# A two-layer streaming encoder step on eight cores: tokens split before they are normalised, and loads, splits and copies moved between engines

## The chip, the cores and the metric

The kernel runs on the 8 cores of one Trainium2 chip. Seven cores (0 to 6) run the program for the prompt, core 7 runs the one for the sample request; both are in one kernel and branch at the start. There is no exchange between the cores. The time is that of the slowest core, in microseconds (us), from a run of the whole chip.

## What is computed

Two layers. Each normalises the tokens, projects them, runs a mixer and a cross-attention into 256 memory tokens, gates, projects out, normalises again and adds. Layer 0 mixes by stick-breaking attention (12 heads of 128), layer 1 by a sliding window (24 heads of 64, 3 key heads) with a bias by distance. Cut to its core:

```python
def rmsnorm(x, g):
    y = xf * lax.rsqrt(jnp.mean(xf * xf, axis=-1, keepdims=True) + EPS)
    return (y * g)
# per layer: x <- x + rmsnorm(W_out @ (concat(mixer, mem_attention) * silu(z)), post_norm)
# [q, k, v | mem_q | z] = W_in @ rmsnorm(x, pre_norm)
# mem k, v = W_mem_kv @ rmsnorm(mem, mem_norm)
def sb_attend(q, k, v, q_pos, k_pos):          # layer 0
    z = einsum('bqhd,bkhd->bhqk', q, k) * SB_HD ** -0.5
    log_1m = where(k_pos < q_pos, log_sigmoid(-z), 0)
    suffix = cumsum(log_1m, reverse=True) - log_1m
    return where(k_pos < q_pos, exp(log_sigmoid(z) + suffix), 0) @ v
```

Everything is 32-bit. A product is exact enough only if both factors are split into a rounded part (hi) and its rest (lo); each product is then three: hi·hi, hi·lo and lo·hi.

## The kernel before

**Staging.** A prompt core holds 512 token columns (K side) of which it computes 192 (Q side). The weights of layer 0 and of the first part of layer 1 come as 88 tiles of 512 KB, numbered in the order of use: 0 to 7 keys and values of the memory (0 to 3 mk, 4 to 7 mv), 8 to 15 values of heads 0 to 7 (v), 16 to 19 gates of the memory (zm), 20 to 23 memory queries (qm), 24 the first key, 25 to 28 more values, 29 the first query, then from 28+3h on the tiles of head h (key, query, gate), 64 to 79 out-projection, 80 to 87 memory of layer 1. The rest of layer 1 is loaded raw, as 26 pieces of 1 MB, into space that the tokens and the ring leave free.

**The ring.** SyncE (SP) issues nearly all loads in one program order. Tiles go round a ring of 6 slots; the load of tile w waits until TensorE is done with tile w-6. On each tile ScalarE makes `w_hi` (L1155) and GpSimd (POOL) makes `w_lo` = tile minus `w_hi` (L685); for the tiles in `vector_lo` VectorE (DVE) makes it instead (L1433). In the heads, POOL waits with the first of a head's three tiles for `carry_lo` of the head (L1613). TensorE (PE) waits in `weights(w)` for `w_lo`. All its matmuls are recorded at one helper line, L704, its transposes at L707. Core 7 has no lo parts and a ring of 12.

**Tokens.** Memory: ScalarE writes `mh_hi` = memory times gain, rounded (L1173), DVE its rest `mh_lo` (L1394); the inverse root comes later, when keys and values are evacuated. Tokens, before: squares `x_sq` (ScalarE), sums (`sum_x`, DVE L1403 to L1406), a matmul with ones, Ln and Exp for the inverse root into the bank, then `scale_block` (DVE L1417), the rounding `prompt_h` (ScalarE L1211) and its rest (`rest_block`, DVE L1425), all by blocks of 128 token columns.

**Evacuation.** The projections go through four banks in turn. Values are copied (L1493), keys copied (L1526), and z, q, zm and qm, which hold the hi·hi + lo·hi part and the hi·lo part side by side in a bank, are scaled and added by `add_halves` (L1515, L1516). The gate then needs ScalarE's exp (L1275) and DVE's L1534 to L1536.

**The bias of layer 1.** A small product makes `bias_rows` (24 rows of 255); SP writes it to DRAM (L616) and then, in 12 pieces of 96 KB (L622, DRAM to DRAM, one per pair of heads), spreads it to `bias_full`, which is loaded whole ahead of layer 1. Which loads the pieces stand between is set by a `divmod` on the tile's number.

**Out-projection of layer 0** (`y`): 8 tiles of output rows m, each with 2 weight tiles. Per m, before: DVE copies one half, adds the other (L1645, L1646), splits two weight tiles (L1433), sums squares; at m = 4 it also makes the rest of layer 1's memory (L1394). ScalarE squares, splits, and rounds the memory. Layer 1's attention runs units whose steps are put in order by a list (s scores, n normalise, t turn, v values).

## Time and profile before

| | us |
|---|---|
| median of 3 runs (480.49 to 533.22) | 480.96 |
| the profiled execution | 480.64 |
| its span on the slowest core (core 1) | 479.0 |
| the fastest prompt core (core 0) / the sample core (core 7) | 467.3 / 461.6 |

On core 1: PE is busy 437.8 us (91%), DVE 277.8 (58%), ScalarE 182.7 (38%), POOL 152.9 (32%). The chain of work that ended last runs 75% through PE, 10% through DVE, 5% through DMA. The DMA engines are 54% busy over the span with 86.27 MB moved. To read it: the busy time of PE says that most of the span is matmuls that must be done; what a change can take is in the gaps between them and in stretches at the lower clock.

### The profile page before, as it was taken

How to read it: one execution, taken by the hardware profiler on the slowest of the kernel's cores; microseconds unless marked ns; L12 is line 12 of the kernel's file. 1: busy time of each engine (PE TensorE's matmuls, PEld its weight loads, DVE VectorE, ACT ScalarE, POOL GpSimd, SP SyncE). 2: the span in 40 equal slices, each digit the busy share in tenths (PEclk: the TensorE clock that was granted, in tenths of full speed). 3: DMA queues.
4: the chain of work that ended last, by engine and by line, in shares of the span. 5: the costliest groups of instructions: out<-in, count | busy, mean ns of one | idle time of the engine just before them, and what ended most of it. 6: DMA issues, size and time to landing. Idle time of an engine off the chain costs nothing.

```text
span 479.0 us, 8611 instructions; the slowest of 8 cores (461.6 to 479.0 us)
## 1 busy us (share of the span) xinstructions
PE 437.8 (91%) x3066; PEld 397.3 (83%) x3066; DVE 277.8 (58%) x513; ACT 182.7 (38%) x291; POOL 152.9 (32%) x68
## 2 busy tenths in 40 slices
PE   0897999994999999999999999999998899989992
PEld 0786999994899989999999999999998898655661
DVE  1869831131288367866676787768778831465412
ACT  3663411113534145455334545543574300043400
POOL 0443374325743255445555434552000000000000
PEclk9998999995999999999999999999999999999996
DMA  6987222265702164346543333335866999999801
GB/s 160 302 270 186 103 91 89 89 169 157 261 20 97 47 217 144 111 181 225 180 139 104 132 98 96 123 135 169 321 216 221 336 325 346 284 360 346 324 1 28
DMA packets 28556, 86.27 MB, mean 180 GB/s; under 512 B 5348, under 2 KB 8476, under 8 KB 28380
## 3 DMA queue, kind: packets, MB, share of 16 engines
q1 hardware_dynamic: 26780, 85.26, 54.3%
q10 hardware_dynamic: 1728, 0.39, 0.4%
q8 instruction: 27, 0.44, 0.4%
q14 instruction: 21, 0.17, 0.1%
HBM read 82.18 MB, written 4.64 MB: 181 GB/s over the span
## 4 chain that ended last, share of the span: by engine, by line
PE 75%; DVE 10%; DMA 5%; issue 3%; ACT 3%; SPq 1%; POOL 0%; DVEq 0%; ACTq 0%; POOLq 0%
PE ps L704 74%; DMA prompt_w_in<-weights 4%; DVE prompt_w_lo L1433 2%; PE ps L707 1%; DMA prompt_mem_tok<-mem 1%; DVE prompt_mh_lo L1394 1%; ACT prompt_prob L1341 1%; ACT prompt_w_hi L1155 1%; DVE prompt_x_sq L1405 1%; DVE prompt_bias L1714 1%; DVE prompt_yT L1381 1%; DVE prompt_carry L1605 1%; POOL prompt_w_lo L685 0%; DVE prompt_stat L1771 0%; ACT prompt_prob L1224 0%
## 5 line engine op out<-in xcount | busy, mean ns | idle before, releaser
L685 POOL TENSOR_TENSOR prompt_w_lo<-prompt_w_in,prompt_w_hi 128x1024 fp32r<-128x1024 f32 x64 | 152.7, 2410 | 176.3 <-ACT prompt_w_hi L1155 99.0
L704 PE MATMUL ps<-prompt_h,prompt_w_hi 128*128 128x384 f32 (+1 forms) x448 | 137.6, 379 | 6.1 <-POOL prompt_w_lo L685 6.1
L1155 ACT ACTIVATE prompt_w_hi<-prompt_w_in 128x1024 fp32r<-128x1024 f32 x88 | 90.9, 1051 | 69.8 <-DMA prompt_w_in<-weights 69.7
L704 PE MATMUL ps<-prompt_h,prompt_w_lo 128*128 128x192 f32 (+1 forms) x352 | 102.8, 292 | 0.0
L704 PEld LDWEIGHTS ps<-prompt_h,prompt_w_hi 128*128 128x128 f32 x448 | 84.9, 192 | 13.6 <-issue 6.3
L704 PEld LDWEIGHTS ps<-prompt_h,prompt_w_lo 128*128 128x128 f32 x352 | 68.5, 195 | 4.2
L704 PE MATMUL ps<-prompt_w_hi,prompt_h 128*128 128x256 f32 x384 | 70.0, 284 | 1.0 <-DVE prompt_mem_v L1462 1.0
L704 PEld LDWEIGHTS ps<-prompt_w_hi,prompt_h 128*128 128x128 f32 x384 | 60.1, 192 | 1.5 <-issue 1.5
L704 PE MATMUL ps<-prompt_w_lo,prompt_h 128*128 128x256 f32 x192 | 54.3, 283 | 0.0
L704 PEld LDWEIGHTS ps<-prompt_w_lo,prompt_h 128*128 128x128 f32 x192 | 36.8, 192 | 0.0
L704 PE MATMUL ps<-prompt_u,prompt_w_hi 128*128 128x384 f32 x128 | 36.8, 360 | 0.0
L704 PE MATMUL ps<-prompt_w,prompt_h 128*64 128x256 f32 (+4 forms) x320 | 35.7, 358 | 0.0
L1433 DVE TENSOR_TENSOR prompt_w_lo<-prompt_w_in,prompt_w_hi 128x1024 fp32r<-128x1024 f32 x24 | 32.2, 1363 | 4.3 <-ACT prompt_w_hi L1155 3.7
L704 PEld LDWEIGHTS ps<-prompt_w,prompt_h 128*64 128x64 f32 (+1 forms) x320 | 24.2, 142 | 10.1 <-issue 1.8
L704 PE MATMUL ps<-prompt_u,prompt_w_lo 128*128 128x192 f32 x128 | 32.0, 250 | 0.0
L1493 DVE COPY prompt_sb_v<-ps 128x256 f32<-128x256 f32 x24 | 9.9, 420 | 36.7 <-PE ps L704 36.1
L704 PE MATMUL ps<-prompt_mh_hi,prompt_w_hi 128*128 128x256 f32 x64 | 18.1, 313 | 14.3 <-ACT prompt_w_hi L1155 13.7
L1272 ACT ACTIVATE prompt_sb_e<-ps 128x704 f32<-128x704 f32 x12 | 9.1, 759 | 49.6 <-PE ps L704 49.6
L704 PEld LDWEIGHTS ps<-prompt_mh_hi,prompt_w_hi 128*128 128x128 f32 x64 | 13.8, 215 | 14.6 <-issue 14.6
L704 PEld LDWEIGHTS ps<-prompt_u,prompt_w_lo 128*128 128x128 f32 x128 | 24.4, 191 | 0.0
L704 PEld LDWEIGHTS ps<-prompt_u,prompt_w_hi 128*128 128x128 f32 x128 | 24.0, 188 | 0.1
L704 PE MATMUL ps<-prompt_w_hi,prompt_mh_hi 128*128 128x256 f32 x64 | 19.2, 300 | 4.2 <-DVE prompt_w_lo L1433 4.2
(182 smaller groups left out, 687.4 us busy)
## 6 DMA issues: line engine op xcount, KB each, us to landing
prompt_w_in<-weights SPq DMA_DIRECT2D x88, 512.0 KB, 4.6
prompt_w<-weights SPq DMA_DIRECT2D x26, 1024.0 KB, 19.4
prompt_mem_tok<-mem SPq DMA_DIRECT2D x4, 512.0 KB, 5.7
prompt_x_tok<-x SPq DMA_DIRECT2D x4, 512.0 KB, 13.0
bias_full<-bias_rows SPq DMA_DIRECT2D x12, 96.0 KB
prompt_bias<-bias_full SPq DMA_DIRECT2D x1, 1152.0 KB, 22.2
out_mk<-prompt_mem_kT SPq DMA_DIRECT2D x2, 512.0 KB, 16.5
out_mv<-prompt_mem_v SPq DMA_DIRECT2D x2, 512.0 KB, 13.9
```

What stands on the lines that cost most here:

```text
L685: G.tensor_tensor(w_lo[:, s, :, :], w_in[:, s, :, :], w_hi[:, s, :, :].bitcast(F32), ALU.subtract).then_inc(S("w_lo_done"), 1)
L704: return nc.tensor.matmul(out, lhs, rhs, start=start, stop=True, skip_group_check=True)
L707: return nc.tensor.transpose(out, in_, ident[0:rows, 0:rows])
L1155: A(w_hi[:, w % RING, :, :], w_in[:, w % RING, :, :], ACT.Copy).then_inc(S("w_hi_done"), 1)
L1272: A(e[:, :], flat[:, 0:SB], ACT.Exp).then_inc(S("a_done"), 1)
L1341: A(prob1[:, c % 2, t, 0:KEYS], prob1[:, c % 2, t, 0:KEYS], ACT.Exp, bias=stat[:, s, 1, t:t + 1], accum_out=stat[:, s, 2, t:t + 1])
L1381: return V.scalar_tensor_tensor(out=dst[:, k, :], in0=src[:, k, :], scalar=gains[:, g, l, k:k + 1], in1=r, op0=ALU.mult, op1=ALU.mult)
L1394: i = V.scalar_tensor_tensor(out=mh_lo[:, k, :], in0=mt[:, k, :], scalar=gains[:, 2, l, k:k + 1], in1=mh_hi[:, k, :].bitcast(F32), op0=ALU ...
L1405: chain(V.tensor_tensor(x_sq[:, k, :], x_sq[:, k, :], x_sq[:, k + 1, :], ALU.add))
L1433: V.tensor_tensor(w_lo[:, s, :, :], w_in[:, s, :, :], w_hi[:, s, :, :].bitcast(F32), ALU.subtract).then_inc(S("w_lo_done_v"), 1)
L1493: done(V.tensor_copy(vtok[:, t, g * 2 * P:(g + 1) * 2 * P], ps[:, bank(name), 0:2 * P]), name)
L1605: V.tensor_tensor(carry[:, KEYS + CHUNK:2 * KEYS], e[:, 512 + CHUNK:512 + KEYS], e[:, 384:512], ALU.add)
```

## The change

Tokens are now handled as the memory was: ScalarE rounds x times gain by slices of rows (`round_x`), DVE makes the rest (`rest_x`), and no root is in it. The inverse root (`rs`, and `rs_tok` with a token per partition) is made after the second block of values and multiplied in at evacuation; it is no longer written into a bank. `add_halves` takes three DVE instructions instead of two, values and keys one as before, with the root as a factor. The squares live in their own space. The first loads are reordered, and tiles 1 to 11 have `w_lo` made by DVE. The first memory-key tile is multiplied as its parts come. The bias pieces go between loads of the heads, one after every second tile. ScalarE copies half of each output tile of layer 0; the memory rest is cut in two (m = 3, 4). In layer 1 a unit is normalised one step later, and the last projection waits for its units in two steps. On core 7 a past key/value load is issued two tiles earlier, and tile 0 ahead of the memory.

```diff
-        self.tok_lo_before = (0, 2 + self.vblocks)
-        self.vector_lo = [] if past else [1, 3, 5, 7] + list(range(T_OUT0 + EARLY_OUT, RING_TILES))
+        self.tok_before = (0, 2 * KT)
+        self.vector_lo = [] if past else list(range(1, T_V + 4)) + list(range(T_OUT0 + EARLY_OUT, RING_TILES))
...
+    order, scored = [], []
     for i, x in enumerate(OWN[:-2]):
         order.append(x)
         if i in turns:
             order.append(turns[i])
+        order += [("n", u) for u in scored]
...
-            order.append(("n", u))
...
-       "h1_ready", "x_new", "y_gained"]
+    + ["sq_done", "sq_summed", "sum_done", "ln_done", "rstd_done", "norm_used", "tok_hi", "tok_lo",
+       "h1_ready", "x_new", "y_copied", "y_gained"]
...
+    rs_tok = take("token_rstd", [sh.vblocks])
+    rq = rs[:, K0:NK]
...
     work = top[0]
+    x_sq = place("x_sq", [KT, NK], work)
+    mem_sq = place("mem_sq", [KT, MEM], work + KT * NK * 4)
...
+        load_tile(0)
         load_mem_half(0)
         load_mem_half(1)
-        load_tile(0)
         load_tile(1)
-        load_x(0)
         load_tile(2)
-        load_x(1)
+        load_tile(3)
         for dst, src in ((consts[:, :], a["consts"]), (sink[:, :], a["sink"]), (bt[0:NBUCKET, :], a["buckets"]), (rb[0:NBUCKET, :], a["rel_bias"])):
             sp.dma_start(dst, src).then_inc(S("consts_in"), 16)
-        load_tile(3)
         load_tile(4)
         load_tile(5)
-        load_x(2)
+        load_x(0)
         if sh.past:
-            load_x(3)
+            for q in range(1, 4):
+                load_x(q)
             for w in range(RING, sh.ring):
                 load_tile(w)
...
             load_tile(w)
             if w == RING and not sh.past:
+                load_x(1)
+            if w == RING + 1 and not sh.past:
+                load_x(2)
                 load_x(3)
...
-            t, rest = divmod(w - (T_V + sh.ring + 6), 3)
+            t, rest = divmod(w - (T_HEAD + 8), 2)
...
-                if sh.past and w == T_HEAD + 2 + 3 * hd + (7 if hd >= 2 else 0):
+                if sh.past and w == T_HEAD + 2 + 3 * hd + (5 if hd >= 2 else 0):
...
+                if m == 0:
+
+                    for half in range(2):
+                        ks = range(half * KT // 2, (half + 1) * KT // 2)
+                        for k in ks:
+                            pe.wait_ge(S("tok_hi"), sh.tok_before[l] + k + 1)
+                            mm(out[:, 0:MEM], w_hi[:, s, k, :], mh_hi[:, k, :], k == 0)
+                        weights(T_MEM[l])
+                        for k in ks:
+                            mm(out[:, 0:MEM], w_lo[:, s, k, :], mh_hi[:, k, :], False)
+                    for k in range(KT):
+                        pe.wait_ge(S("tok_lo"), sh.tok_before[l] + k + 1)
+                        i = mm(out[:, 0:MEM], w_hi[:, s, k, :], mh_lo[:, k, :], False)
+                    finish(i, name)
+                    yield
+                    continue
...
+                if name == ("v", 0, 0):
+                    pe.wait_ge(S("tok_lo"), KT + k + 1)
...
+
+        def norm_tokens():
+
+            pe.wait_ge(S("ln_done"), 1)
+            pe.wait_ge(S("bias_sb"), 1)
+            pe.wait_ge(S("sq_summed"), 2)
+            mm(ps[:, NORM_BANK, 0:NK], ones, rs[:, 0:NK], True)
+            for t in range(sh.vblocks):
+                i = mm(ps[:, O_BANK, 2 * P + t:2 * P + t + 1], rs[:, t * P:(t + 1) * P], ones[:, 0:1], t == 0)
...
                 values(("v", g, t), (h,) if sh.past else (h[:, :, 0, :], h[:, :, 1, :]), slice(t * P, (t + 1) * P), P, s)
+                if g == 0 and t == min(1, sh.vblocks - 1):
+                    norm_tokens()
...
+            for u, (g, _) in enumerate(units):
+                if g in ((2,) if c else (0, 1)):
+                    pair_step_done(pe, ("v", u), "free")
+            if c:
                 multiply_group(out, p, gated, KT, False, range(0, KT // 2))
-                moved(pe, ("out1", 0))
-                turn_tiles(("y1t", 0), y_tok[:, 0, :])
+                for u, (g, _) in enumerate(units):
+                    if g == "m":
+                        pair_step_done(pe, ("v", u), "free")
...
-            pe.wait_ge(S("sq_done"), 5 + KT + 2 + half + 1)
+            pe.wait_ge(S("sq_done"), 6 + KT + 2 + half + 1)
             for k in range(half * KT // 2, (half + 1) * KT // 2):
                 i = mm(ps[:, NORM_BANK, 0:NO], ones, y1_sq[:, k, :], k == 0)
             return i
 
-        sum_outputs(0)
         moved(pe, ("out1", 1))
         turn_tiles(("y1t", 1), y_tok[:, 1, :])
+        sum_outputs(0)
...
+        def rstd_tokens():
+            act.wait_ge(S("sum_done"), 2)
+            A(rs_tok[:, :], ps[:, O_BANK, 2 * P:2 * P + sh.vblocks], ACT.Ln, bias=eps[:, :], scale=1.0 / D)
+            A(rs[:, 0:NK], ps[:, NORM_BANK, 0:NK], ACT.Ln, bias=eps[:, :], scale=1.0 / D).then_inc(S("ln_done"), 1)
+            act.wait_ge(S("ln_done"), 2)
+            A(rs_tok[:, :], rs_tok[:, :], ACT.Exp, scale=-0.5)
+            A(rs[:, 0:NK], rs[:, 0:NK], ACT.Exp, scale=-0.5).then_inc(S("rstd_done"), 1)
...
+        def round_x(q):
+
+            if sh.past:
+                return
+            act.wait_ge(S(f"x_in{q}"), 16)
+            for k in range(q * KT // 4, (q + 1) * KT // 4):
+                A(h[:, k, 0, :], x_tok[:, k, :], ACT.Copy, scale=gains[:, 0, 0, k:k + 1]).then_inc(S("tok_hi"), 1)
...
+        split_hi(0)
         round_mem(0, 0)
+        square_mem(0)
         round_mem(0, 1)
-        split_hi(0)
-        for half in range(2):
-            act.wait_ge(S(f"mem_in{half}"), 16)
-        squares(mem_sq[:, :, :], mt[:, :, :])
         split_hi(1)
-        square_x(0)
-        split_hi(2)
-        square_x(1)
-        split_hi(3)
-        split_hi(4)
+        square_mem(1)
+        for w in range(2, RING):
+            split_hi(w)
         act.wait_ge(S("consts_r"), 2)
         rstd(0, MEM + MT, rs_mem)
-        split_hi(5)
-        square_x(2)
+        round_x(0)
         split_hi(6)
-        square_x(3)
+        round_x(1)
+        square_x(0)
         split_hi(7)
+        round_x(2)
+        round_x(3)
         split_hi(T_V)
         split_hi(T_V + 1)
-        rstd(1, NK, rs, ps[:, NORM_BANK, :])
-        for t in range(0 if sh.past else sh.vblocks):
-
-            act.wait_ge(S("tok_scaled"), t + 1)
-            cols = slice(t * P, (t + 1) * P)
-            A(h[:, :, 0, cols], x_tok[:, :, cols], ACT.Copy).then_inc(S("tok_hi"), 1)
-        for w in range(T_V + 2, T_QM + 1):
+        for q in range(1, 4):
+            square_x(q)
+        split_hi(T_V + 2)
+        split_hi(T_V + 3)
+        rstd_tokens()
+        for w in range(T_V + 4, T_QM + 1):
             split_hi(w)
         for m in range(MH):
...
+            if not sh.past:
+                projected(act, ("out", m))
+                A(yT[:, m, :], ps[:, bank(("out", m)), 0:NQ], ACT.Copy).then_inc(S("y_copied"), 1)
             if m == 2:
                 round_mem(1, 0)
                 round_mem(1, 1)
             if m < KT - 2:
                 for w in range(T_OUT0 + RING + 3 + 2 * m, T_OUT0 + RING + 3 + 2 * m + 2):
                     split_hi(w)
+            moved(act, ("out", m))
+            squares(y_sq[:, m, :], yT[:, m, :])
         rstd(2, NQ)
         split_hi(RING_TILES - 3)
...
+            dve.wait_ge(S("sq_done"), 2 + 4)
+            chain(V.tensor_tensor(x_sq[:, 0:4, :], x_sq[:, 0:4, :], x_sq[:, 4:8, :], ALU.add))
+            chain(V.tensor_tensor(x_sq[:, 0:2, :], x_sq[:, 0:2, :], x_sq[:, 2:4, :], ALU.add))
+            V.tensor_tensor(rs[:, 0:NK], x_sq[:, 0, :], x_sq[:, 1, :], ALU.add).then_inc(S("sq_summed"), 1)
...
             else:
-                i.then_inc(S("sq_summed"), 1)
...
+                    dve.wait_ge(S("tok_hi"), KT + k + 1)
+                    V.scalar_tensor_tensor(out=h[:, k, 1, :], in0=x_tok[:, k, :], scalar=gains[:, 0, 0, k:k + 1],
+                                           in1=h[:, k, 0, :].bitcast(F32), op0=ALU.mult, op1=ALU.subtract).then_inc(S("tok_lo"), 1)
...
+        for w in range(2, RING):
+            split_lo(w)
...
+        for m in range(MH):
+            mem_keys_evac(0, m)
+        dve.wait_ge(S("bias_ready"), 1)
+        V.tensor_copy(bias_rows[0:SWH, :], ps[0:SWH, O_BANK, 0:REL]).then_inc(S("bias_sb"), 1)
+        rest_x(0)
+        split_lo(6)
+        rest_x(1)
         split_lo(7)
-        dve.wait_ge(S("rstd_done"), 2)
-        scale_block(0)
-        for t in range(0 if sh.past else sh.vblocks):
-            if t < sh.vblocks - 1:
-                scale_block(t + 1)
...
+        rest_x(2)
+        mem_values_evac(0, 1, 0)
+        rest_x(3)
+        split_lo(8)
+        split_lo(9)
         mem_values_evac(0, 0, 1)
         mem_values_evac(0, 1, 1)
-        V.tensor_copy(bias_rows[0:SWH, :], ps[0:SWH, O_BANK, 0:REL]).then_inc(S("bias_sb"), 1)
+        sum_x()
+        split_lo(T_V + 2)
+        split_lo(T_V + 3)
+        dve.wait_ge(S("rstd_done"), 2)
 
         def value_evac(g, t):
             name = ("v", g, t)
             projected(dve, name)
-            done(V.tensor_copy(vtok[:, t, g * 2 * P:(g + 1) * 2 * P], ps[:, bank(name), 0:2 * P]), name)
+            done(V.tensor_scalar(vtok[:, t, g * 2 * P:(g + 1) * 2 * P], ps[:, bank(name), 0:2 * P], rs_tok[:, t:t + 1], None,
+                                 ALU.mult), name)
...
+            if not sh.past:
+                chain(V.tensor_copy(dst, ps[:, b, NQ:2 * NQ]))
+                chain(V.tensor_tensor(ps[:, b, 0:NQ], ps[:, b, 0:NQ], dst, ALU.add))
+            done(V.scalar_tensor_tensor(out=dst, in0=ps[:, b, 0:NQ], scalar=scale, in1=rq, op0=ALU.mult, op1=ALU.mult), name)
...
-                done(V.tensor_copy(kT[:, hd % 2, :], ps[:, bank(("k", hd)), 0:NK]), ("k", hd))
+                done(V.tensor_tensor(kT[:, hd % 2, :], ps[:, bank(("k", hd)), 0:NK], rs[:, 0:NK], ALU.mult), ("k", hd))
...
-            chain(V.tensor_copy(yT[:, m, :], ps[:, b, 0:NQ]))
+            dve.wait_ge(S("y_copied"), m + 1)
...
-            if m == 4:
-                mem_rest(1, 0)
-                mem_rest(1, 1)
+            if m in (3, 4):
+                mem_rest(1, m - 3)
```

What SP issues at the start. Before, up to the loads that follow the memory's tiles (`prompt_w_in` is a 512 KB weight tile, `prompt_mem_tok` a half of the memory, `prompt_x_tok` a quarter of the tokens):

```order
L546 DMA prompt_gains<-gains 128x48
L540 DMA prompt_mem_tok<-mem 128x1024 x2
L535 DMA prompt_w_in<-weights 128x1024 x2
L544 DMA prompt_x_tok<-x 128x1024
L535 DMA prompt_w_in<-weights 128x1024
L544 DMA prompt_x_tok<-x 128x1024
```

and now:

```order
L547 DMA prompt_gains<-gains 128x48
L536 DMA prompt_w_in<-weights 128x1024
L541 DMA prompt_mem_tok<-mem 128x1024 x2
L536 DMA prompt_w_in<-weights 128x1024 x3
L555 DMA prompt_consts<-consts 128x576
```

Tile 0 has moved ahead of the memory, and the tokens behind five more tiles. Further on in SP's queue, around the tiles 20 to 28, as a piece of the difference:

```order
-L616 DMA bias_rows<-prompt_bias_rows 24x255
-L535 DMA prompt_w_in<-weights 128x1024 x5
-L622 DMA bias_full<-bias_rows 128x1x192
-L535 DMA prompt_w_in<-weights 128x1024 x3
-L622 DMA bias_full<-bias_rows 128x1x192
-L535 DMA prompt_w_in<-weights 128x1024 x3
-L622 DMA bias_full<-bias_rows 128x1x192
+L536 DMA prompt_w_in<-weights 128x1024 x4
+L619 DMA bias_rows<-prompt_bias_rows 24x255
+L536 DMA prompt_w_in<-weights 128x1024 x11
```

The three pieces that stood between these loads are gone from here; the tiles follow one another. On DVE, a head's evacuation (key, query, gate `z`) and its gate, before:

```order
L1526 COPY prompt_sb_kT<-ps 128x512
L1515 TENSOR_SCALAR prompt_sb_qT<-ps 128x192
L1516 SCALAR_TENSOR_TENSOR prompt_sb_qT<-ps,prompt_sb_qT 128x192
L1515 TENSOR_SCALAR prompt_z<-ps 128x192
L1516 SCALAR_TENSOR_TENSOR prompt_z<-ps,prompt_z 128x192
L1534 TENSOR_SCALAR prompt_sig<-prompt_sig 128x192
```

and now:

```order
L1557 TENSOR_TENSOR prompt_sb_kT<-ps,prompt_rstd 128x512
L1545 COPY prompt_sb_qT<-ps 128x192
L1546 TENSOR_TENSOR ps<-ps,prompt_sb_qT 128x192
L1547 SCALAR_TENSOR_TENSOR prompt_sb_qT<-ps,prompt_rstd 128x192
L1545 COPY prompt_z<-ps 128x192
L1546 TENSOR_TENSOR ps<-ps,prompt_z 128x192
L1547 SCALAR_TENSOR_TENSOR prompt_z<-ps,prompt_rstd 128x192
L1565 TENSOR_SCALAR prompt_sig<-prompt_sig 128x192
```

Query and gate each have one instruction more, the middle one writing into the bank; the key's copy has become a product of a bank and an SBUF tile.

## Rows read from the trace of the kernel before

**Rows 1.** Cores: span of each and mean granted clock of TensorE

```profile
core 1: 479.0 us, clock 0.978
...
core 6: 469.0 us, clock 0.985
core 7: 461.6 us, clock 0.986
```

**Rows 2.** Waits, core 1: engine waiting <- releaser: us in total, times, longest

```profile
ACT prompt_sb_e L1272 <- PE ps L704: 49.6, 12, 4.3
...
PE ps L704 <- POOL prompt_w_lo L685: 6.1, 1, 6.1
...
PE ps L704 <- DVE prompt_w_lo L1433: 4.2, 3, 2.3
...
PE ps L704 <- DVE prompt_rstd L1366: 1.6, 1, 1.6
PE ps L707 <- DVE prompt_z_tok L1734: 1.6, 1, 1.6
...
PE ps L704 <- DVE prompt_u L1795: 1.0, 1, 1.0
```

**Rows 3.** Timeline, core 1: start, duration, engine, work, [idle before <-releaser]; SyncE, ScalarE, VectorE

```profile
97.08 0.71 SPq L622 DMA_DIRECT2D bias_full<-bias_rows  x1
...
110.32 1.06 ACT L1155 ACTIVATE prompt_w_hi<-prompt_w_in 128x1024 fp32r<-128x1024 f32 x1 [7.36 <-DMA prompt_w_in<-weights]
...
108.05 0.36 DVE L1515 TENSOR_SCALAR prompt_mem_q<-ps 128x192 f32<-128x192 f32 x1 [1.46 <-PE ps L704]
...
121.77 0.36 DVE L1515 TENSOR_SCALAR prompt_mem_q<-ps 128x192 f32<-128x192 f32 x1 [2.28 <-PE ps L704]
...
124.04 0.36 DVE L1515 TENSOR_SCALAR prompt_mem_q<-ps 128x192 f32<-128x192 f32 x1 [1.45 <-PE ps L704]
```

**Rows 4.** Windows, core 1, around tile 21: busy time of each engine

```profile
108.00:114.00 6.00, 0.00 (x0) 0.02 (x1) 0.71 (x2) 3.64 (x6) 2.48 (x2) 0.66 0.78 234
114.00:120.00 6.00, 5.99 (x23) 6.00 (x23) 0.72 (x2) 0.29 (x2) 4.52 (x2) 0.50 0.32 94
```

**Rows 5.** Timeline, core 6, POOL at the same place

```profile
104.03 14.27 POOL L685 TENSOR_TENSOR prompt_w_lo<-prompt_w_in,prompt_w_hi 128x1024 fp32r<-128x1024 f32 x6 [0.44 <-ACT prompt_w_hi L1155]
```

**Rows 6.** Timeline, core 1, start of the kernel: ScalarE, then VectorE

```profile
10.59 1.71 ACT L1173 ACTIVATE prompt_mh_hi<-prompt_mem_tok,prompt_gains 128x256 fp32r<-128x256 f32 x4 [1.27 <-DMA prompt_mem_tok<-mem]
...
38.33 3.36 DVE L1433 TENSOR_TENSOR prompt_w_lo<-prompt_w_in,prompt_w_hi 128x1024 fp32r<-128x1024 f32 x1
...
62.13 0.42 DVE L1493 COPY prompt_sb_v<-ps 128x256 f32<-128x256 f32 x1 [2.46 <-PE ps L704]
```

**Rows 7.** Chain of waits, core 1: start, us, piece of work and its count

```profile
16.38 11.54 PE ps L704 x72
...
41.94 13.16 PE ps L704 x96
56.04 40.56 PE ps L704 x336
```

**Rows 8.** Timeline, core 1, heads of layer 0: VectorE, then TensorE

```profile
169.97 2.50 DVE L1605 TENSOR_TENSOR prompt_carry<-prompt_sb_e 128x128 f32<-128x128 f32 x1
...
241.60 0.28 DVE L1605 TENSOR_TENSOR prompt_carry<-prompt_sb_e 128x128 f32<-128x128 f32 x1
...
244.15 0.56 DVE L1613 TENSOR_TENSOR prompt_carry_lo<-prompt_carry,prompt_carry_hi 128x384 fp32r<-128x384 f32 x1
...
245.06 0.39 PE L704 MATMUL ps<-prompt_carry_hi,prompt_minus_ones 128*128 128x384 f32 x1
```

**Rows 9.** Windows, core 1, layer 1

```profile
376.00:452.00 76.00, 74.01 (x618) 55.84 (x618) 34.76 (x76) 15.38 (x53) 0.00 (x0) 1.00 1.00 342
452.00:460.00 8.00, 6.77 (x62) 5.15 (x64) 2.46 (x7) 1.70 (x4) 0.00 (x0) 1.00 0.09 34
```

**Rows 10.** Waits, core 7 (the sample program): same columns as rows 2

```profile
PE ps L704 <- DMA sample_past_kT<-past_k: 3.6, 1, 3.6
```

111 lines of the change are left out of this document (31 added, 80 removed).

## The prediction

> **What bounds the kernel now.** I read the list of cores first, since the time is that of the slowest. Core 1 takes 479.0 us, core 6, which does the same work, 469.0, and core 7, the sample program, 461.6 [rows 1]. A change therefore has to be priced on core 1, and core 6 is a control: what core 1 has and core 6 lacks is worth about 10 us. Then the waits of TensorE on core 1. Apart from the start there are few, and the longest is one wait of 6.1 us for a `w_lo` of POOL [rows 2]. Then the timeline and the windows around it: it sits at tile 21. PE does nothing from 108 to 114 and runs at the lower of its two clock levels from 114 to 120 (0.50 of 2.4 GHz is 1.2) [rows 4]. The chain of waits gives the pace elsewhere: 336 matmuls in 40.56 us, 0.1207 us for one of the 256-column form [rows 7]. So the kernel is bound by PE wherever PE is fed, and the change can earn only in the gaps: the start, tile 21, the end of layer 0, a few waits in layer 1. Spans first, and the run from them: the profiled run is 480.64 for a span of 479.0, so 1.6 lies around it, and the median of the runs, 480.96, is 0.3 above the profiled one.
>
> **The start, −9.5.** Both kernels need the same 16 pieces of 512 KB before the values can flow, so the order of loads doesn't make them shorter. What changes is what PE may do. Before, PE starts in earnest at 16.38 [rows 7] (second memory half rounded from 10.59, for 1.71 [rows 6], then its rest), and then must stop for the root of the tokens, the scaling, the rounding and the rest: the fourth block of the first values is evacuated at 62.13 [rows 6], and the 96 matmuls from 41.94 take 13.16 where 96 × 0.1207 is 11.6, the half clock after the stop [rows 7].
> After, the same work up to that copy is 4 memory-key tiles, 4 memory-value tiles and 4 blocks of values, 24 matmuls of that form each: 288 × 0.1207 = 34.8. Tile 0 and the first memory half are there by the time at which now the second half is rounded, so it begins at about 11.1. To that I add, as estimates: 3.8 in the first tile, which goes at the pace of its parts (the second half rounds until about 12.3, the eight rests follow); 0.9 for the lower clock until it rises; 0.7 of waits for two `w_lo`; 1.4 at the token root, which waits for the sum of squares on DVE. 11.1 + 34.8 + 6.8 = 52.7, against 62.13: I take 9.5. Bounds: without any of those waits but the first tile's, 12; if half of the gain is lost to waits as long as today's three for DVE's `w_lo` (4.2 in all [rows 2]), about 5.
> DVE makes 11 `w_lo` instead of 4 by then: 7 × 1.2 = 8.5 more, against four blocks of scalings and their rests gone. One such split took 3.36 while POOL was at work [rows 6]; with tiles 1 to 11 on DVE, POOL is silent from tile 0 to tile 12, so I count 1.2 each. If that cover is gone (something else stretches them by the same 2.1), 11 × 2.1 = 23 us more of DVE work stand in a stretch of some 34, in which its 11 splits and 16 rests already fill the greater part: the gain would go. The token parts (8 roundings, 8 rests) are made while the memory's matmuls run (8 × 2.9 = 23 us).
>
> **The bias pieces, −8.7.** SP issues a piece at 97.08 between the loads of tiles 20 and 21; tile 21 reaches ScalarE only at 110.32, after 7.36 us idle for the DMA [rows 3]. The four queries of the memory are evacuated at 108.05, (118.67), 121.77 and 124.04. Undisturbed they follow at 2.27 (the last two), so the last would come at 108.05 + 3 × 2.27 = 114.86, 9.2 earlier [rows 3]. 6.1 of that is the wait, 3.1 the lower clock. With the pieces gone from there, what is left is POOL's own pace: core 6 runs six splits back to back in 14.27, 2.38 each [rows 5], against 2.27 for PE. That is 0.1 a tile, some 0.5 over the stretch. 9.2 − 0.5 = 8.7. Core 6's 10 us agree with it.
> The pieces now stand in the heads, all 12. Six of them stood there before and no wait for a tile shows in the list [rows 2]: ScalarE waits 49.6 us in all, up to 4.3 at a time, for PE ahead of the 12 heads' first exponential (L1272) [rows 2], which is what a late tile can use up. I count nothing. If that cover were gone, a piece would cost up to the same 6.1.
> The Trainium skill ("DMA: Bandwidth & Descriptors", section "Two DMAs through the same engine are not ordered") says that within a queue of a DMA engine descriptors start in order, so a load behind a piece waits for it wherever it stands; the stretch around tile 21 agrees, with 7.36 us. By that rule the delay is moved, not removed, and the sum rests on the heads' cover.
>
> **The end of layer 0, −1.6.** DVE paces it: copy, add, two splits, a sum per m. PE waits 1.6 for the last sum (L1366) [rows 2]. Half of the copies go to ScalarE and the memory rest is spread, so this wait goes. Bounds 0 and 2.8 (that and its tile's `w_lo` of DVE, the wait behind it).
>
> **Layer 1, −2.4.** The normalise step a stage later and the split wait take away z_tok's wait (1.6) and u's (1.0) [rows 2]; I take 2.4 of 2.6. Bounds 0 and 3.
>
> **The new instructions, +0.4.** Each query and gate costs DVE one instruction more, 0.36 and a gap of 0.1, so 0.46, by the evacuations shown [rows 3]. Two in each of 11 heads are 10 us of DVE, beside PE, which has no free time there. What counts is the slack of the chain that goes through DVE to PE: `carry_lo` ends at 244.15 + 0.56 = 244.71, PE takes it at 245.06 [rows 8], 0.35 to spare in this head, and more in the others that I looked at. One or two heads may go over by 0.1 to 0.3. Bounds 0 and 1.2. The eight gates and queries of the memory get theirs beside PE, and nobody waits. Values and keys keep one instruction each.
>
> **Sum.** 479.0 − 9.5 − 8.7 − 1.6 − 2.4 + 0.4 = 457.2. Core 7 must not stand above that: it stands at 461.6 [rows 1], and its wait of 3.6 for a past key [rows 10] goes with the loads two tiles earlier; with the lower clock behind it, in core 1's proportion (9.2 for 6.1), that is 5.4, to 456.2. The two are nearly level. With 1.6 around the span 458.8, and by the median 459.
>
> **Rivals.**
> *A. The start gives nothing.* DVE, with 11 splits, is late for each tile. For: a split has taken 3.36 [rows 6]. Against: POOL was running then. Time: 459 + 9.5 = 468.5.
> *B. Layer 1 is bound by its loads.* From 376 to 452 the DMA engines are busy all the time at 342 GB/s, then 0.09 [rows 9]: the stream ends about 10 us before the last weights are needed, as PE takes them until beyond 460. The whole shifts with layer 0, and only the 4.0 gained behind it eat into the slack. But some loads start in the heads, where now twice as many pieces go. If the slack is eaten, +3.5: 462.5.
> *C. Core 7 or the POOL pace binds.* Core 7 gains nothing: 461.6 + 1.6 = 463.2. POOL's splits, 2.38 each [rows 5], leave a wait of some us around tiles 20 to 23: up to 4, 463.
> *D. Slower: DVE's evacuation waits for POOL.* One such instruction, two SBUF inputs, takes 2.50 beside POOL, and 0.28 alone [rows 8]. If the new ones with two inputs were caught like that, up to 2.2 each, the DVE part of a head would grow over the 14 or so that a head takes (five from 169.97 to 241.60 [rows 8] make 14.3). It decides when the head's loop on DVE is 2 us longer than PE's, since 21.8 / 11 = 2.0. With two caught in a head, 4.4 more against a slack of at most 1 to 2: 459 + 11 × 2.4 = 485; with one, no change in sign. Against: the copy and the sum read a bank, and those that read a bank (0.36 [rows 3], the key's copy) keep their time in the heads that I saw.
> The Trainium skill ("SBUF — State Buffer", section "Who interferes with whom") has it that a VectorE instruction with at most one SBUF input, outside the two-port modes, does not contend with GpSimd, and one with two does. The 2.50 of L1605, two SBUF inputs, agrees; the three new ones have a bank as the other input. By it D gives nothing.
> *E. The piece in the heads is not covered*: a piece in a head costs some 1 to 2 us in three of them: 462 to 465, within the range.
>
> **How the numbers follow.** Forecast case (all four gains, within a few us) 0.62, A 0.12, B 0.08, C and E 0.14, D 0.04. Range 452 to 469: below by the bounds (start 12, end 2.8, layer 1 3.0, no new cost: 5 under, and 2 for core 6's figure), above to A; outside lie D and a few combinations, under 2 in 10. The bound of faster by 2% is 471.3 (about what a measurement of this kernel can tell from no change). Within 2% needs A with another miss (0.04), C or E with half of a large gain gone (0.04), or a little of D (0.01): 0.09. Slower by 2%: D at its full size, 0.03. Faster 0.88.
>
> **What would show it.** Right: in the changed kernel's list of waits for core 1, no wait for a POOL `w_lo` above 1; PE busy and the full clock from 97 to the heads; the fourth value block evacuated at about 52.6; `w_lo` of tiles 1 to 11 at 1.2 us each; the waits for L1366's sum, z_tok and u gone; core 1 within 3 us of core 6. Wrong: splits of 2 us and more on DVE in the first 40 us (A); a DMA share of 1.00 right up to the last raw weights and PE waiting for them (B); core 7 slowest (C); L1545 to L1547 above 1 us (D); ScalarE idle for DMA in the heads and PE waiting behind it (E).

## The result and the profile after

The changed kernel takes 476.17 us (median of 5 runs, 475.31 to 477.14), the kernel before 482.49 in the same runs (480.49 to 533.22); the ratio of the two is 0.9891, with an interval of 0.9866 to 0.9916. So it takes 1.1% less, where 4.6% was forecast; that lies within the 2% that the prediction counted as no change, a case to which it gave 0.09. In some executions, whatever the kernel, cores ran at a lower granted clock and took longer: 533.22 here, 528.84 in the run with the pieces back, 483.1 in the one with the pieces off the raw loads, 507.43 and 491.53 in the one with POOL's splits; the ratios leave them out. In the profiled run the cores have moved together: core 1, which had been the slowest [rows 1], is now the fastest of the prompt's, and core 2 sets the time (in the other four runs it was core 0, 2, 4 or 6 by turns). Core 1 itself went from 479.0 to 467.4, 11.6 less, while the slowest core gained 5.5.

The list of cores, changed kernel:

```profile
core 1: 467.4 us, clock 0.989
core 2: 473.5 us, clock 0.986
...
core 6: 472.2 us, clock 0.985
core 7: 461.4 us, clock 0.988
```

To see where the time went, I cut each span at the same five events, read from the timelines of VectorE and TensorE: the fourth value block evacuated, the last memory query evacuated, the first and the last `carry_hi` product of the heads, and the first addition to `x_res`. Each column is the length of the stretch on the slowest core; the forecast's column is the prediction's sum cut in the same way.

| stretch, us | before, core 1 | forecast | after, core 2 | after, all prompt cores |
|---|---|---|---|---|
| start to fourth value block | 62.1 | 52.6 | 55.1 | 52.7 to 55.1 |
| to the last memory query | 62.4 | 53.7 | 53.7 | 53.7 to 53.8 |
| to the first head's carry product | 50.9 | 50.9 | 50.4 | 50.3 to 50.4 |
| heads, to the last one's | 152.2 | 152.6 | 155.4 | 155.2 to 156.5 |
| out-projection, to the addition | 45.4 | 43.8 | 54.7 | 51.0 to 55.1 |
| layer 1 | 106.0 | 103.6 | 104.3 | 103.1 to 105.5 |

The first two rows came as forecast or nearly, 15.7 of 18.2. The fourth gave back 3.2 and the fifth 9.3. The waits of TensorE on core 2 show the new places:

```profile
PE ps L707 <- DVE prompt_w_lo L1468: 7.0, 4, 4.6
PE ps L707 <- DVE prompt_rstd L1413: 1.9, 1, 1.9
PE ps L707 <- DVE prompt_carry_lo L1644: 1.3, 3, 0.7
PE ps L710 <- DVE prompt_prob L1585: 1.1, 1, 1.1
PE ps L707 <- DVE prompt_sb_qT L1547: 1.0, 2, 0.7
```

The wait of 6.1 for POOL [rows 2] is gone, and the ones for z_tok and u too. The one for the sum of squares (L1366, now L1413) is still there. The waits for DVE's `w_lo` have changed place: before, none of the three [rows 2] stood in the out-projection (two in the start, one of 1.2 just behind the addition to `x_res`); now the waits of 4.6 and 0.9 do. The 4.6 can be followed in the timelines of core 2 (columns as in [rows 3]). First VectorE:

```profile
328.78 0.36 DVE L1677 TENSOR_TENSOR prompt_yT<-ps,prompt_yT 128x192 f32<-128x192 f32 x1 [3.75 <-ACT prompt_yT L1327]
333.08 0.36 DVE L1677 TENSOR_TENSOR prompt_yT<-ps,prompt_yT 128x192 f32<-128x192 f32 x1 [3.94 <-ACT prompt_yT L1327]
333.36 2.35 DVE L1468 TENSOR_TENSOR prompt_w_lo<-prompt_w_in,prompt_w_hi 128x1024 fp32r<-128x1024 f32 x2
...
344.53 0.36 DVE L1677 TENSOR_TENSOR prompt_yT<-ps,prompt_yT 128x192 f32<-128x192 f32 x1 [5.40 <-ACT prompt_yT L1327]
```

In the same microseconds ScalarE:

```profile
327.40 1.06 ACT L1182 ACTIVATE prompt_w_hi<-prompt_w_in 128x1024 fp32r<-128x1024 f32 x1 [4.15 <-DMA prompt_w_in<-weights]
328.36 0.31 ACT L1327 ACTIVATE prompt_yT<-ps 128x192 f32<-128x192 f32 x1
...
331.45 1.06 ACT L1182 ACTIVATE prompt_w_hi<-prompt_w_in 128x1024 fp32r<-128x1024 f32 x1 [1.72 <-DMA prompt_w_in<-weights]
...
332.67 0.31 ACT L1327 ACTIVATE prompt_yT<-ps 128x192 f32<-128x192 f32 x1
333.32 1.06 ACT L1182 ACTIVATE prompt_w_hi<-prompt_w_in 128x1024 fp32r<-128x1024 f32 x1 [0.34 <-DMA prompt_w_in<-weights]
```

And TensorE, at the matmul that had to wait longest:

```profile
334.72 0.66 PE L707 MATMUL ps<-prompt_u,prompt_w_hi 128*128 128x384 f32 x1 [4.59 <-DVE prompt_w_lo L1468]
```

VectorE's addition for the second tile (333.08) has waited 3.94 for ScalarE's copy. That copy (L1327) stands at 332.67, not because its bank was late but because ScalarE was busy with its queue: it had waited 1.72 for a load at 331.45, split the tile, squared, and only then came to the copy. Behind the addition stand VectorE's two splits (333.36), and TensorE waits 4.59 for the first of them. Over the eight tiles the additions waited 17.6 us for the copies, as the list of waits of core 2 says:

```profile
DVE prompt_yT L1677 <- ACT prompt_yT L1327: 17.6, 7, 5.4
```

Before, the same addition followed VectorE's own copy, which waited for nothing but the bank. Behind the long wait comes a stretch at the lower of TensorE's two clock levels (a window of core 2, columns as in [rows 4]):

```profile
334.00:341.00 7.00, 6.28 (x24) 6.31 (x25) 4.60 (x6) 6.04 (x13) 0.00 (x0) 0.52 0.14 35
```

The granted clock is 0.52 there, and 1.00 from 330 to 373 on core 1 before. 7 × 0.48 = 3.4 is my estimate of what it costs. With the 5.5 of waits for `w_lo` and 0.3 more for the sum that makes 9.2, the 9.3 by which the stretch grew.

In the heads, TensorE's `carry_hi` products give the period. Before they come every 13.91 us, and the last after 13.0. The timeline of TensorE on core 2 after:

```profile
201.62 0.41 PE L707 MATMUL ps<-prompt_carry_hi,prompt_minus_ones 128*128 128x384 f32 x1
```

and one head later:

```profile
216.46 0.39 PE L707 MATMUL ps<-prompt_carry_hi,prompt_minus_ones 128*128 128x384 f32 x1
```

Between these two lie 14.84. The eleven periods are 14.40, 14.05, 14.05, 14.84, 14.48, then 13.90 five times, then 14.03. Two things are in them. One is a late tile in the fourth and fifth; SyncE on core 2:

```profile
184.97 0.59 SPq L625 DMA_DIRECT2D bias_full<-bias_rows  x1
185.66 0.42 SPq L586 DMA_DIRECT2D prompt_w<-weights  x1
...
201.29 0.59 SPq L625 DMA_DIRECT2D bias_full<-bias_rows  x1
201.98 0.89 SPq L586 DMA_DIRECT2D prompt_w<-weights  x1
204.55 0.33 SPq L536 DMA_DIRECT2D prompt_w_in<-weights  x1
```

and ScalarE:

```profile
200.35 1.06 ACT L1182 ACTIVATE prompt_w_hi<-prompt_w_in 128x1024 fp32r<-128x1024 f32 x1 [4.61 <-DMA prompt_w_in<-weights]
...
214.97 1.06 ACT L1182 ACTIVATE prompt_w_hi<-prompt_w_in 128x1024 fp32r<-128x1024 f32 x1 [3.32 <-DMA prompt_w_in<-weights]
```

ScalarE waits 4.61 for the tile at 200.35 and 3.32 for the one at 214.97. The load of each stands behind a bias piece and a raw load of 1 MB (184.97 and 185.66; 201.29 and 201.98). The other is on VectorE, at the gate's evacuation:

```profile
190.53 0.36 DVE L1545 COPY prompt_z<-ps 128x192 f32<-128x192 f32 x1 [1.03 <-PE ps L707]
190.99 0.37 DVE L1546 TENSOR_TENSOR ps<-ps,prompt_z 128x192 f32<-128x192 f32 x1
191.46 0.36 DVE L1547 SCALAR_TENSOR_TENSOR prompt_z<-ps,prompt_rstd 128x192 f32<-128x192 f32 x1
192.38 2.46 DVE L1565 TENSOR_SCALAR prompt_sig<-prompt_sig 128x192 f32<-128x192 f32 x1 [0.56 <-ACT prompt_sig L1319]
194.94 1.35 DVE L1566 RECIPROCAL prompt_sig<-prompt_sig 128x192 f32<-128x192 f32 x1
```

Beside it POOL, with a head's three splits:

```profile
187.63 7.09 POOL L688 TENSOR_TENSOR prompt_w_lo<-prompt_w_in,prompt_w_hi 128x1024 fp32r<-128x1024 f32 x3 [6.97 <-DVE prompt_carry_lo L1644]
```

The three instructions of the evacuation take 0.36 or 0.37 each, as forecast. But the next one, L1565 (a scalar added to an SBUF tile, 0.25 when alone), takes 2.46: it ends at 194.84, when POOL has just ended its third split (187.63 + 7.09 = 194.72). Before, the same instruction (L1534) met POOL too, but not in every head; core 1:

```profile
179.82 0.53 DVE L1534 TENSOR_SCALAR prompt_sig<-prompt_sig 128x192 f32<-128x192 f32 x1 [0.56 <-ACT prompt_sig L1275]
...
193.73 1.90 DVE L1534 TENSOR_SCALAR prompt_sig<-prompt_sig 128x192 f32<-128x192 f32 x1 [0.56 <-ACT prompt_sig L1275]
```

In three of the eleven heads with a next one it took 0.26 to 0.53, and from the end of this head's `carry_lo` to the end of the next lay only 12.8 to 13.0. In the other eight it took 1.6 to 2.5, and between the ends lay 14.0 to 14.4, more than TensorE's 13.91. The three short ones kept `carry_lo` ahead of TensorE.

### The profile page after: what moved, and what is told of

The parts are those of the page before. It is cut to its first block, busy times and chain, and to the rows that moved or that the text cites. A ratio compares the mean times of both kernels' runs of the same rounds, so it can differ in the third digit from the quotient of the medians.

```text
span 473.5 us, 8717 instructions; the slowest of 8 cores (461.4 to 473.5 us)
## 1 busy us (share of the span) xinstructions
PE 438.7 (93%) x3074; PEld 396.9 (84%) x3074; DVE 282.2 (60%) x512; ACT 186.0 (39%) x306; POOL 135.8 (29%) x61
## 4 chain that ended last, share of the span: by engine, by line
PE 75%; DVE 9%; DMA 7%; issue 4%; ACT 2%; SPq 0%; DVEq 0%; ACTq 0%
PE ps L707 73%; DMA prompt_w_in<-weights 5%; PE ps L710 2%; DVE prompt_w_lo L1468 2%; DMA prompt_mem_tok<-mem 2%; DVE prompt_sig L1565 1%; DVE prompt_carry L1642 1%; DVE prompt_sig L1566 1%; DVE prompt_sb_e L1625 1%; DVE prompt_sp_lo L1638 1%; DVE prompt_yT L1428 1%; ACT prompt_prob L1268 0%; DVE prompt_carry_lo L1644 0%; ACT prompt_y_sq L1185 0%; DVE prompt_sp_hi L1637 0%
## 5 line engine op out<-in xcount | busy, mean ns | idle before, releaser
L688 POOL TENSOR_TENSOR prompt_w_lo<-prompt_w_in,prompt_w_hi 128x1024 fp32r<-128x1024 f32 x57 | 135.6, 2407 | 180.6 <-ACT prompt_w_hi L1182 109.1
L707 PE MATMUL ps<-prompt_h,prompt_w_hi 128*128 128x384 f32 (+1 forms) x448 | 134.3, 373 | 0.0
L707 PEld LDWEIGHTS ps<-prompt_h,prompt_w_hi 128*128 128x128 f32 x448 | 83.3, 188 | 7.2
L707 PEld LDWEIGHTS ps<-prompt_h,prompt_w_lo 128*128 128x128 f32 x352 | 66.8, 190 | 4.3
L707 PE MATMUL ps<-prompt_u,prompt_w_hi 128*128 128x384 f32 x128 | 40.0, 381 | 5.5 <-DVE prompt_w_lo L1468 5.5
L1468 DVE TENSOR_TENSOR prompt_w_lo<-prompt_w_in,prompt_w_hi 128x1024 fp32r<-128x1024 f32 x31 | 37.5, 1243 | 0.6 <-ACT prompt_w_hi L1182 0.5
L1524 DVE TENSOR_SCALAR prompt_sb_v<-ps,prompt_token_rstd 128x256 f32<-128x256 f32 x24 | 11.4, 482 | 36.9 <-PE ps L707 34.2
L707 PEld LDWEIGHTS ps<-prompt_u,prompt_w_hi 128*128 128x128 f32 x128 | 25.7, 201 | 6.0 <-issue 6.0
L1565 DVE TENSOR_SCALAR prompt_sig<-prompt_sig 128x192 f32<-128x192 f32 x12 | 22.4, 1863 | 6.5 <-ACT prompt_sig L1319 6.5
L707 PEld LDWEIGHTS ps<-prompt_u,prompt_w_lo 128*128 128x128 f32 x128 | 26.0, 203 | 0.0
```

Of the source, the lines that this page charges most:

```text
L688: G.tensor_tensor(w_lo[:, s, :, :], w_in[:, s, :, :], w_hi[:, s, :, :].bitcast(F32), ALU.subtract).then_inc(S("w_lo_done"), 1)
L707: return nc.tensor.matmul(out, lhs, rhs, start=start, stop=True, skip_group_check=True)
L1468: V.tensor_tensor(w_lo[:, s, :, :], w_in[:, s, :, :], w_hi[:, s, :, :].bitcast(F32), ALU.subtract).then_inc(S("w_lo_done_v"), 1)
L1524: done(V.tensor_scalar(vtok[:, t, g * 2 * P:(g + 1) * 2 * P], ps[:, bank(name), 0:2 * P], rs_tok[:, t:t + 1], None, ALU.mult), name)
L1565: chain(V.tensor_scalar(sigma, sigma, 1.0, None, ALU.add))
```

## The experiments

The parts were undone or done alone, one at a time. "Median" is that of a run's own executions; ratios are against the kernel before in the same runs.

**VectorE's copies back (changed kernel).**

```diff
-            dve.wait_ge(S("y_copied"), m + 1)
+            chain(V.tensor_copy(yT[:, m, :], ps[:, b, 0:NQ]))
...
-                projected(act, ("out", m))
-                A(yT[:, m, :], ps[:, bank(("out", m)), 0:NQ], ACT.Copy).then_inc(S("y_copied"), 1)
+            moved(act, ("out", m))
+            squares(y_sq[:, m, :], yT[:, m, :])
...
-            moved(act, ("out", m))
-            squares(y_sq[:, m, :], yT[:, m, :])
```

> The changed kernel with one part undone: in the out-projection of layer 0 VectorE makes both halves of each output tile again, and ScalarE squares them ahead of its splits, as before. Theory T (the copy on ScalarE stands in its program order behind splits that wait for a load, so VectorE's addition, its next two w_lo and the bank of the tile wait with it): the stretch from the last carry_lo (314.3 on core 2) to x_new (369.1), 54.8 us, falls back to about 45.9, as before the change, and the time from 476 to 467-471. Rival R (the bias pieces and the later loads make the tiles of the out-projection late by themselves): the stretch stays at 51 to 55 and the time within 2 us of 476.

Measured: 469.07, ratio 0.9756 (0.9728 to 0.9783). The stretch of the out-projection is 45.6 to 47.7 on the seven cores, 47.7 on the slowest. The other stretches are as in the changed kernel (heads 153.7 to 155.3, layer 1 103.7 to 104.8). The waits of TensorE, core 1:

```profile
PE ps L707 <- DVE prompt_w_lo L1465: 3.4, 4, 1.4
PE ps L707 <- DVE prompt_rstd L1410: 1.3, 1, 1.3
...
PE ps L710 <- DVE prompt_z_tok L1761: 0.5, 1, 0.5
```

The longest wait for a `w_lo` is 1.4 instead of 4.6. Theory T holds, R falls. The stretch comes back to what it was, and not below: the wait for the sum stays at 1.3.

**ScalarE's copies alone (kernel before).** The same edit the other way round, in the kernel before.

> The kernel before with one part of the change alone: ScalarE copies half of each output tile of layer 0 and squares it after its splits. Theory T (it puts the bank's release, VectorE's addition and its next splits behind ScalarE's waits for loads): the stretch from the last carry_lo to the addition to x grows from 45.5 to 51 to 55 on every core, and the time by 6 to 9, 487 to 490. Rival (it hurt only in the company of the other edits, which made the tiles late): within 2 of the kernel before.

Measured: 489.89, ratio 1.0176 (1.0123 to 1.0229). The stretch is 51.6 to 56.2, and VectorE's additions wait as they did in the changed kernel, here on core 3:

```profile
DVE prompt_yT L1649 <- ACT prompt_yT L1283: 17.3, 5, 6.0
```

The median over the seven cores grows from 45.8 to 54.7 when the part is added, and falls from 53.8 to 46.4 when it is undone: 8.8 and 7.3.

**The pieces back (changed kernel)**, `divmod(w - (T_V + sh.ring + 6), 3)` again.

> The changed kernel with the twelve bias pieces back at their old places, one after every third tile from tile 20. Theory: the stall ahead of tile 21 comes back (PE waits some 6 us and the clock halves around 90 to 105, +9), heads 4 and 5 of layer 0 lose their 1.5 us of late tiles, the out-projection stays slow: 476 + 9 - 1.5 = 483 to 484. Rival (with the start made earlier and nothing else in the way, the pieces are covered there too): no stall, 474.5 to 476. If the pieces were what slows the out-projection, 54.8 us of it would fall to 46 and the time be near 475 even with the stall.

Measured: 482.95, ratio 1.0021 (0.9997 to 1.0044). The stall is back; a window of core 2 (columns as in [rows 4]):

```profile
102.00:108.00 6.00, 3.28 (x12) 3.31 (x13) 0.00 (x0) 2.88 (x6) 5.77 (x3) 0.66 0.60 187
```

and in the list of TensorE's waits there:

```profile
PE ps L707 <- POOL prompt_w_lo L688: 5.2, 1, 5.2
```

The stretch to the last memory query is 57.9 to 61.9 instead of 53.7, so the pieces' old place costs up to 8.2 and their new place is what gained it. The out-projection stays at 53.4 to 55.2: the pieces have no part in its loss. In the heads something was learned: no period of 14.84 any more, but none of 13.90 either. They are 14.40, 14.04, 14.05, 14.40 and then 14.03 to 14.05 to the end, together 155.2 on every core. That is 3.0 more than in the kernel before with no late tile among them, and 0 to 1.3 less than with the pieces.

**The pieces alone (kernel before)**, `divmod(w - (T_HEAD + 8), 2)`.

> The kernel before with one part of the change alone: the bias pieces between the loads of the heads, one after every second tile. Theory: no wait ahead of tile 21 on any core, the memory queries follow at 2.27, so the slowest core gains 9.2 and gives back some 1.5 in the heads where a piece and a raw load of 1 MB stand ahead of a tile: 480.6 - 7.7 = 473. Rival (the delay only moves into the heads, as each load behind a piece waits for it): 478 to 482.

Measured: 474.26 (473.82 to 479.23), ratio 0.9883 (0.9847 to 0.9919). The stretch to the last memory query is 53.2 to 53.7 on all seven cores (before: 53.2 to 62.4), the heads 152.1 to 153.4. The waits of TensorE on core 3, the slowest, where the fourth and fifth head took 14.76 and 14.30:

```profile
PE ps L704 <- DVE prompt_sb_qT L1516: 0.5, 1, 0.5
```

No wait for POOL's `w_lo` is in the list. So the delay that the pieces cause is covered in the heads but for 0 to 1.3 us, and the rival falls. This one edit alone brings as much as the whole change did. In its last five runs core 7 took 469.3 to 472.5, as long as the slowest prompt core or nearly.

**Two-instruction evacuation (changed kernel).** The root is left out of queries, gates and their memory counterparts, which isn't the reference's result.

```diff
-                chain(V.tensor_copy(dst, ps[:, b, NQ:2 * NQ]))
-                chain(V.tensor_tensor(ps[:, b, 0:NQ], ps[:, b, 0:NQ], dst, ALU.add))
+                chain(V.tensor_scalar(dst, ps[:, b, 0:NQ], scale, None, ALU.mult))
```

> The changed kernel with queries and gates evacuated in two VectorE instructions as before; the root of the tokens is left out of them, so that part of the computation is missing. It prices the third instruction. Theory (heads 1 to 3 are 0.13 to 0.49 us longer than PE's own 13.91 because the gate's first instruction comes later and waits for POOL's third split): those heads return to 13.91, worth 0.7, and the last one from 14.03 to 13.0, worth 1.0; heads 4 and 5 keep the 1.5 us of the late tile. 476 - 1.5 = 474 to 475.5. Rival (evacuation waits for POOL and costs more than its 0.46): 470 or less.

Measured: 473.02, ratio 0.9846 (0.9816 to 0.9875), lower than I expected. The heads take 152.0 to 153.0 instead of 155.2 to 156.5, the out-projection 52.4 to 54.5. Core by core the third instruction costs 2.2 to 4.5 in the heads, 2.6 as a median: more than heads 1 to 3 alone, since the late tiles now cost up to 0.5 in heads 4 and 5, and 0.4 in the last period, and not 1.5. The gate's first instruction still waits for POOL in most heads, but some escape again (0.26 and 0.38 on core 0, 12.7 and 12.8 between the ends of `carry_lo`). The chain has room again to take up what comes late.

**The sigmoid on ScalarE (changed kernel).** L1565 and L1566 leave VectorE.

```diff
...
+            A(sig[:, :], sig[:, :], ACT.Ln, bias=1.0).then_inc(S("sig_a"), 1)
+            act.wait_ge(S("sig_a"), 2 * hd + 2)
+            A(sig[:, :], sig[:, :], ACT.Exp, scale=-1.0).then_inc(S("sig_exp"), 1)
```

> The changed kernel, and in the heads the sigmoid of the gate is made whole on ScalarE (Exp, Ln of one plus it, Exp of the negative), so VectorE's L1565 and L1566 are gone there. Theory (the heads that take 14.04 and more instead of PE's 13.91 do so because the gate's first SBUF-only VectorE instruction waits for the end of POOL's third split and carry_lo comes after it): heads 1 to 3 return to 13.9 and the last to 13.0, the 12 heads take 152.1 to 153.4 instead of 155.3, and the time is 473 to 474. Rival (the time of the third evacuation instruction itself, not the wait for POOL, lengthens the chain; then ScalarE's two further instructions only replace one delay by another): 475.5 to 477.

Measured: 472.09, ratio 0.9788 (0.9754 to 0.9822). The heads take 152.0 to 153.8; each period is 13.90 to 13.97 and the last 12.98 or 12.99, but for the fourth, 13.90 to 15.65, where the late tile is. With the third evacuation instruction still there, the heads are back at TensorE's own pace. This edit takes two things off VectorE at once, the wait behind POOL and the 1.6 us of the two instructions themselves. The traces tell them apart: with the two instructions in place, before and with two evacuation instructions, the loop takes 14.0 and more in the heads where L1534 or L1565 waits for POOL, and 12.6 to 13.0 where it escapes. What had lengthened the heads was that wait, to which the third instruction had pushed L1565 in every head.

**Both, the copies on VectorE and the sigmoid on ScalarE.**

> Both: VectorE's copies in the out-projection as in the first experiment, and the sigmoid on ScalarE. Theory: the two gains are in different stages and add: 469.1 - 2.5 = 466 to 467. Rival (the earlier heads only make the out-projection wait longer for its tiles): 468.5 to 469.5.

Measured: 468.82 (466.09 to 472.38), ratio 0.9749 (0.9677 to 0.982), too wide to tell 467 from 469. In its two slowest runs core 7 is the last, at 469.4 and 470.8. On the prompt cores the gains add: they end at 458.6 to 464.5 in the profiled run, against 461.8 to 467.5 with the copies alone. Core 6 is an exception in the heads: its fifth period takes 18.41 (156.5 in all, where the others take 152.0 to 153.4).

**POOL's splits at the start (VectorE's copies kept)**, `vector_lo` from 1, 3, 5, 7 again.

> The kernel of the first experiment (VectorE's copies) with one part undone: tiles 2, 4, 6 and 8 to 11 are split by POOL again, as before the change. Theory (the start gained because POOL is silent there and VectorE's instructions keep their own 1.2 us): VectorE's instructions in the first 45 us stretch to 2 and 3 us beside POOL, the fourth value block comes 2 to 5 us later than at 51.6 to 55.7, and the time is 471 to 474. Rival (the gain of the start is all in the later root, and who splits doesn't matter): within 1 of 469.1.

Measured: 474.78 and 474.56, two runs and no interval, against 469.07. The fourth value block comes at 59.5 to 62.1 instead of 51.6 to 55.7. VectorE and POOL on core 1, and what TensorE waits for there:

```profile
23.58 2.84 DVE L1465 TENSOR_TENSOR prompt_w_lo<-prompt_w_in,prompt_w_hi 128x1024 fp32r<-128x1024 f32 x1 [0.49 <-ACT prompt_w_hi L1182]
...
36.04 3.56 DVE L1457 SCALAR_TENSOR_TENSOR prompt_h<-prompt_x_tok,prompt_gains,prompt_h 128x512 fp32r<-128x512 f32 x2
...
39.92 5.31 DVE L1457 SCALAR_TENSOR_TENSOR prompt_h<-prompt_x_tok,prompt_gains,prompt_h 128x512 fp32r<-128x512 f32 x2
...
61.24 0.48 DVE L1521 TENSOR_SCALAR prompt_sb_v<-ps,prompt_token_rstd 128x256 f32<-128x256 f32 x1 [2.40 <-PE ps L707]
```

```profile
36.16 11.32 POOL L688 TENSOR_TENSOR prompt_w_lo<-prompt_w_in,prompt_w_hi 128x1024 fp32r<-128x1024 f32 x4 [4.11 <-ACT prompt_w_hi L1182]
```

```profile
PE ps L707 <- DVE prompt_rstd L1445: 3.1, 1, 3.1
```

A split of 1.22 takes 2.84, a pair of rests of 1.39 takes 3.56 and 5.31. TensorE waits 4.5 there for VectorE (3.1 for the tokens' sum of squares, 1.0 and 0.4 more) and nowhere for a `w_lo` of POOL, so it is VectorE's stretched instructions and not POOL's own pace that cost the time. That is more than I expected, nearly the whole gain of the start: without a silent POOL, the later root alone would have brought next to nothing. Whether a silent POOL without the later root would do isn't tested. The prediction's "if that cover is gone" was the right condition.

**The old order of layer 1 (VectorE's copies kept).**

> The kernel of the first experiment (VectorE's copies) with one part undone: in layer 1 a unit is normalised in the same stage as before, and the last projection waits for all its units at once. Theory (these two edits take away the waits for z_tok, 1.6, and u, 1.0): layer 1, from the first addition to x to the end, takes 106 to 106.5 instead of 104.5, and the time is 1.5 to 2.5 above 469.1, 470.6 to 471.6. Rival (layer 1 is bound by its loads and its order doesn't matter): 469.

Measured: 471.47, ratio 0.9788 (0.9745 to 0.9832). Layer 1 takes 106.2 to 109.8 instead of 103.7 to 104.8, and the two waits are back, on core 0:

```profile
PE ps L710 <- DVE prompt_z_tok L1757: 2.0, 1, 2.0
...
PE ps L707 <- DVE prompt_u L1818: 1.0, 1, 1.0
```

**The pieces off the raw loads (copies and sigmoid moved)**, `divmod(w - (T_HEAD + 9), 2)`.

> The kernel with VectorE's copies and the sigmoid on ScalarE, and the bias pieces moved by one tile, so that none is issued together with one of the raw 1 MB loads of the heads. Theory (heads 4 and 5 lose 0.9 and 0.5 us because a piece and a raw load stand ahead of the same tiles): those heads return to 13.9, and the time is 1 to 1.5 below that of the kernel without this move, about 465.5. Rival (the pieces alone make the tiles late): no difference.

Measured: 468.9 (464.81 to 470.73, three runs), ratio 0.9683 (0.9612 to 0.9755). On all seven prompt cores every period is 13.90 to 13.95 and the last 12.99, 152.0 in all: the late tile in heads 4 and 5 needed both the piece and the raw load. The prompt cores end at 460.0 to 463.1. The time doesn't show it, for core 7 is now last, 469.2 in the profiled run.

**The best version: the same, with core 7's pieces at their old places.**

> The best of the parts: VectorE's copies in the out-projection, the sigmoid of the heads on ScalarE, the prompt's bias pieces off the raw loads, and core 7's pieces at the places of the kernel before. Theory (the last kernel's prompt cores stand at 460 to 463 and core 7 alone at 461 to 469, where an output of its first key held ScalarE for 9.65 us behind a burst of loads; with the old places core 7 took 453.6): core 7 falls to 453 to 456, the slowest prompt core sets the time, 464 to 465.5. Rival (core 7's long issue has to do with the sigmoid or with chance): core 7 stays at 461 to 470 in some runs and the time at 466 to 470.

Measured: 465.72 (median of 7), ratio 0.9677 (0.9645 to 0.971), faster than both kernels. The prompt cores end at 457.9 to 464.3. But core 7 did not fall to 456: 463.3 to 464.8, once 469.5. The 453.6 on which I had built was of one run; in the eight others of that kernel that count, core 7 had taken 464.8 to 472.4. ScalarE's queue on core 7 in the run with 469.5:

```profile
102.69 9.83 ACTq L1300 DMA_DIRECT2D out_k<-sample_sb_kT  x1
```

The issue of one small output holds ScalarE, and with it the first head's exponential, for 9.83 us; TensorE then waits 10.3. On this point the rival holds.

**The sigmoid on ScalarE in the prompt's program only.**

> The last kernel, with the sigmoid on ScalarE in the prompt's program alone; core 7 makes it on VectorE again. In that kernel core 7 was the slowest in nearly all runs, 463.3 to 464.8, once 469.5, where the issue of its first key's output held ScalarE for 9.83 us. Theory (the longer ScalarE work of core 7 and this issue belong together): core 7 falls below 461, the prompt cores set the time, 464 to 465. Rival (the issue is long because of the loads issued in the same microseconds, whatever ScalarE does): core 7 stays at 461 to 470 and the time at 465 to 466.

Measured: 465.98, ratio 0.9668 (0.9629 to 0.9706), core 7 at 463.3 to 470.8. The same issue takes 3.82 there:

```profile
100.82 3.82 ACTq L1300 DMA_DIRECT2D out_k<-sample_sb_kT  x1
```

So core 7's own sigmoid isn't its cause. In the kernel before, in the changed one and in the eight others it took 0.37 or 0.38. What makes it long stays open; SyncE issues a burst of loads in the same microseconds also where it took 0.38.

## Why the prediction failed, step by step

- **Start, −9.5: right on the same core, 7.0 between the slowest ones.** Core 1 evacuates the fourth block at 52.7, where 52.6 was forecast; core 2, whose first matmul comes at 12.07, at 55.1. That core 1 fits so closely is in part luck: its first product came at 10.11 and not 11.1, the waits for `w_lo` were 0.3 and not 0.7, the first tile took 6.9 where the sum has 7.6 (24 products, 3.8 and 0.9 for the clock), and products for the bias and the memory's root (22.76 to 24.33), 1.6, were not in the sum at all. At the root TensorE did not wait for 1.4, as I had it, but worked for 1.7 (products with ones, on core 2 from 47.31 to 48.97). The condition was the one named, VectorE's splits at 1.2 beside a silent POOL (the experiment with POOL's splits).
- **Bias pieces, −8.7: right.** 62.4 became 53.7; alone in the kernel before the new place makes it 53.2 on the same core, and undone in the changed one up to 8.2 come back. Core 6's 10 us agreed only in part: 7.9 of them were in this stretch, 2.2 in the start.
- **Pieces in the heads, nothing: missed, by 0 to 1.3 us in the changed kernel.** "I count nothing" rested on ScalarE's idle time [rows 2]. Six pieces stood in the heads before, but spaced by three tiles; now some go together with a raw load, and with those taken apart no head is late. Rival E named it; its price of 1 to 2 us each was met where the heads ran at 13.90 (up to 1.8 with the sigmoid moved).
- **End of layer 0, −1.6: this is the step that failed.** "Half of the copies go to ScalarE and the memory rest is spread, so this wait goes." I counted the copy as 0.36 taken off VectorE, and didn't ask what stood ahead of it on ScalarE: two splits per tile, each waiting for a load. "DVE paces it" was the first error: on core 1 before, TensorE was busy 41.4 of the 43 us from 330 to 373, at the full clock and with one wait of 1.6, so work taken off VectorE could bring little more than that 1.6. The stretch grew by 9.3 instead of losing 1.6, an error of 10.9 us out of the 16.3 between the forecast span and the measured one. Some 7 to 9 of it is the copies, shown from both sides (7.3 undone, 8.8 alone). The wait for the sum, which was to go, stayed (1.3 to 1.9). ScalarE's waits for loads stood between its squares in that stretch before, too, and I had looked there only for what VectorE did; core 1 of the kernel before:

```profile
340.36 1.06 ACT L1155 ACTIVATE prompt_w_hi<-prompt_w_in 128x1024 fp32r<-128x1024 f32 x1 [3.99 <-DMA prompt_w_in<-weights]
```

- **New instructions, +0.4: mechanism half right, size wrong.** They take 0.36 each, and don't wait for POOL, against rival D. But I priced their slack at `carry_lo` alone. They move the gate's next instruction, and that one does wait for POOL. Before, it escaped in three heads (12.8 to 13.0 between two ends of `carry_lo`), after in none, and the loop of VectorE and POOL sets the pace at 14.04. The slack of 0.35 was less than it looked, too: 0.15 lies between the end of `carry_lo` and the product even where TensorE waits for it. Measured in the heads: 3.2 on the slowest core with the late tiles, 3.0 with the pieces back and no late tile, 2.2 to 4.5 by the experiment.
  The Trainium skill ("SBUF — State Buffer", section "Who interferes with whom") names scalar-and-tile operations within SBUF among those that can take the shared ports. The trace agrees: 0.25 alone, 2.46 beside POOL. By that rule L1565, not the new instructions, was the one to look at.
- **Layer 1, −2.4: mechanism right, 1.7 on the slowest core, about 2 as a median**, confirmed by the old order. The waits for z_tok and u went as forecast, but one for `prob` grew from 0.4 to 1.1 and one of 0.8 for `y_tok` is new.
- **Core 7, −5.4: did not come.** It took 461.4 in the profiled run, where 461.6 stood before and 456.2 was forecast (454.7 to 463.2 in the five runs). The wait for a past key at 128 is gone, and one of 3.0 stands at 194:

```profile
PE ps L707 <- DMA sample_past_kT<-past_k: 3.0, 1, 3.0
```

  So core 7 gained nothing, as in rival C, but it did not set the time here.

The range (452 to 469) missed the time because it held no case in which the out-projection loses: with the forecast's 43.8 for it the measured span would be 462.6, within the range. Of the change's other parts, the first tile in parts, the order of the first loads and the memory rest cut in two were never taken apart.

## What to carry to other kernels

When a short operation is moved to an engine that is mostly idle, read what its queue waits for just ahead of it: an idle engine that stands waiting for a load hands that wait on to whoever needs the moved result. An instruction that costs nothing by its own time can still push the next one into another engine's busy period; look at the whole loop, here `carry_lo` to POOL's three splits to the gate and back (14.04 us), and not at one slack. And measure a change of many edits part by part: here one line (the place of the bias pieces) was worth as much as the whole, and 7 us more were to be had by leaving one part out.

## What the hardware did that I had not expected

The heads have two periods, 13.90 and 14.04 us, and both come from the traces. From the end of `carry_lo` to the product that takes it there are 0.15 us where TensorE waits. Without a late tile it is 0.15 in every head, and TensorE follows the loop of VectorE and POOL at 14.04 to the end. On five of the seven cores of the changed kernel the late tile left `carry_lo` ahead of TensorE, 0.82 on core 2; TensorE then runs at its own 13.90, while the loop stays at 14.03 and the lead shrinks by 0.14 a head (0.69, 0.56, 0.42, 0.28, 0.15) until the last. So on these cores the heads take 155.2 to 155.9 with the late tile, and 155.2 where the pieces stand elsewhere. On core 6 the late tile (15.76) left no lead, the periods stayed at 14.04 and the heads took 156.5; why, stays open. And the issue of one small output on core 7's ScalarE took 0.38 us in some kernels and 3.82 to 9.83 in the four that have VectorE's copies and the sigmoid on ScalarE (in the last of them in the prompt's program alone); each was traced in one execution.
